# Depthwise convolution on TensorE with four taps packed in the contraction, from shifted copies made by on-chip DMAs

### Which function is being tuned?

```python
def conformer_conv(x, pw1_w, pw1_b, dw_w, dw_b, norm_g, norm_b, pw2_w, pw2_b):
    h = x @ pw1_w + pw1_b
    a, g = jnp.split(h, 2, axis=-1)
    h = a * jax.nn.sigmoid(g)
    h = lax.conv_general_dilated(          # depthwise, 31 taps, centred
        h, dw_w[:, None, :].astype(h.dtype), window_strides=(1,),
        padding=[(CONV_HALF, CONV_HALF)],
        dimension_numbers=('NWC', 'WIO', 'NWC'),
        feature_group_count=D_MODEL) + dw_b
    h = jax.nn.silu(layer_norm(h, norm_g, norm_b))
    return h @ pw2_w + pw2_b
```

### What does the change do?

Tiles 0 and 1 stay on VectorE; tiles 2 to 7 go to TensorE, none to GpSimd. For each TensorE tile the 128 channels are taken as four groups (j) of 32. Sixteen DMAs for each pair of tiles copy each group of `glu` four times, shifted by k = 0 to 3 columns, to partitions 32k to 32k+31 of `shifts`. One matmul then contracts 128 partitions, four taps of 32 channels, and writes 32 partitions of PSUM; eight of them add up 32 taps of one group, and four groups fill the 128 partitions of a bank. GpSimd writes the 128x32 tap matrices, four tiles ahead and two later. These DMAs stand in the queue between the last panels of the second pointwise product and those of the experts. VectorE's taps are unrolled. The variance is summed in 32-row parts, copied once, and finished by two matmuls. Three instead of two panels of the second pointwise product are rounded ahead of the mean. The tap weights come by more and smaller DMAs, and buffers of the module move and share space.

```diff
 
-DVE_EARLY, DVE_LATE, POOL_TILE, PE_TILES = (0, 1, 2), (4,), 3, (5, 6, 7)
-TAP_GROUP = 4
-EARLY_TAPS = 10
+DVE_TILES, PE_TILES = (0, 1), (2, 3, 4, 5, 6, 7)
+QUAD = 32
+SHIFTS = 4
+TAP_GROUPS = 8
+SHIFT_LEN = T + SHIFTS * TAP_GROUPS - SHIFTS
+TAP_RING = 4
 
...
 
+        conv = ExitStack()
+        shifted = sb("shifted", [P, len(PE_TILES) * SHIFTS * SHIFT_LEN], where=conv)
+        shifts = shifted[:, :].rearrange("p (m j u) -> p m j u", m=len(PE_TILES), j=SHIFTS)
+        cv_sq = shifted[:, 0:KT * T].rearrange("p (m t) -> p m t", m=KT)
+        pw2_b = shifted[:, len(PE_TILES) * SHIFTS * SHIFT_LEN - D:]
+        tap_mats = sb("tap_mats", [P, TAP_RING * SHIFTS * TAP_GROUPS * QUAD], where=conv)
+        tap_rows = tap_mats[0:TAP_GROUPS, 0:SHIFTS * D]
+        conv_rows = sb("conv_rows", [40, P], where=conv)
+        conv_cols = sb("conv_cols", [P, 40], where=conv)
+        taps = sb("taps", [P, 256], where=conv)
+        glu = sb("glu", [P, KT, T + 2 * HALF_TAPS + 2], where=conv)
+        cv = sb("cv", [P, KT, T], where=conv)
+        sig = cv[:, 4:8, :]
+        cv_var = sb("cv_var", [P, TT], where=conv)
+        cv_rstd = sb("cv_rstd", [P, TT], where=conv)
+        diag = sb("diag", [P, TT, P], where=conv)
+        own_rows = sb("own_rows", [32, len(DVE_TILES) * P], where=conv)
+        var_part = sb("var_part", [P, T], where=conv)
+        mean_w = sb("mean_w", [P, P], where=conv)
+        quad_w = sb("quad_w", [P, 1], where=conv)
...
+        CONV_BANK = (4, 5, 6, 7, 0, 1)
...
+            for half in range(3):
+                m = PE_TILES[2 * half]
+                sp.wait_ge(glu_done, m + 2)
+                if half == 2:
+                    sp.wait_ge(x_scaled, 3)
+                for j in range(SHIFTS):
+                    for k in range(SHIFTS):
+                        sp.dma_start(shifts[QUAD * k:QUAD * k + QUAD, 2 * half:2 * half + 2, j, :],
+                                     glu[QUAD * j:QUAD * j + QUAD, m:m + 2, k:k + SHIFT_LEN]
+                                     ).then_inc(shifts_in[half], 16)
 
             with sp.Fori(0, EXPERTS) as e:
                 load_ffn(N_MOE, e, moe_w_gate[0, bass.ds(e, 1)][0], moe_w_up[0, bass.ds(e, 1)][0],
...
             nc.gpsimd.memset(glu[:, :, :], 0.0).then_inc(pads_zero, 1)
-            nc.gpsimd.memset(tap_rows[:, :], 0.0).then_inc(pads_zero, 1)
+            nc.gpsimd.memset(tap_rows, 0.0).then_inc(pads_zero, 1)
+            nc.gpsimd.memset(own_rows[:, :], 0.0).then_inc(pads_zero, 1)
             nc.gpsimd.memset(mean_w[:, :], 1.0 / D).then_inc(pads_zero, 1)
-            pool.wait_ge(pads_zero, 2)
-            pool.dma_start(tap_rows[0:TAPS, :], conv_dw_w[0]).then_inc(conv_in, 16)
+            nc.gpsimd.memset(quad_w[:, :], 1.0 / QUAD).then_inc(pads_zero, 1)
+            pool.wait_ge(pads_zero, 3)
+            pool.dma_start(own_rows[0:TAPS, :], conv_dw_w[0][:, 0:len(DVE_TILES) * P]).then_inc(conv_in, 16)
+            by_quad = tap_rows.rearrange("g (m k c) -> g m k c", k=SHIFTS, c=QUAD)
+            last = TAP_GROUPS - 1
+            for k in range(SHIFTS):
+                rows = conv_dw_w[0][0:last * SHIFTS, :].rearrange("(g k) (m c) -> g k m c", k=SHIFTS, c=QUAD)
+                pool.dma_start(by_quad[0:last, :, k, :], rows[:, k, :, :]).then_inc(conv_in, 16)
+            for k in range(TAPS - last * SHIFTS):
+                row = last * SHIFTS + k
+                pool.dma_start(by_quad[last:last + 1, :, k, :],
+                               conv_dw_w[0][row:row + 1, :].rearrange("o (m c) -> o m c", c=QUAD)
+                               ).then_inc(conv_in, 16)
...
             load_norm(2, ln_mix_g[1], ln_mix_b[1])
 
+            def tap_matrices(t):
+
+                quads = consts[:, C_QUADS:C_QUADS + QUAD].unsqueeze(1).broadcast_to([P, SHIFTS * TAP_GROUPS, QUAD])
+                own = taps[:, 64 + 32 * t:96 + 32 * t].unsqueeze(2).broadcast_to([P, SHIFTS * TAP_GROUPS, QUAD])
+                at = (t % TAP_RING) * D
+                nc.gpsimd.tensor_tensor(tap_mats[:, at:at + D].rearrange("p (a c) -> p a c", c=QUAD), quads, own,
+                                        ALU.mult).then_inc(tap_mat_ready, 1)
+
+            pool.wait_ge(taps_ready, 2)
+            for t in range(TAP_RING):
+                tap_matrices(t)
+
             pool.wait_ge(xT_psum, 12)
             nc.gpsimd.tensor_scalar(X[:, :, :], X[:, :, :], ALPHA, None, ALU.mult).then_inc(x_scaled, 1)
             pool.wait_ge(x_scaled, 1)
-            pool.wait_ge(conv_in, 96)
+            pool.wait_ge(conv_in, 208)
             for tt in range(TT):
-                nc.gpsimd.tensor_tensor(X[:, tt, :], X[:, tt, :], pw2_b[:, :], ALU.add).then_inc(x_scaled, 1)
-
-            m = POOL_TILE
-            pool.wait_ge(taps_ready, 2)
-            pool.wait_ge(glu_done, 4)
-            nc.gpsimd.tensor_scalar(cv[:, m, :], glu[:, m, 0:T], taps[:, m, 0:1], conv_cols[:, 16 + m:17 + m],
-                                    ALU.mult, ALU.add).then_inc(conv_pool, 1)
...
+                nc.gpsimd.tensor_tensor(X[:, tt, :], X[:, tt, :], pw2_b, ALU.add).then_inc(x_scaled, 1)
+
+            for t in range(TAP_RING, len(PE_TILES)):
+                pool.wait_ge(conv_psum, t - TAP_RING + 1)
+                tap_matrices(t)
             pool.wait_ge(cvar_ready, 1)
             nc.gpsimd.tensor_tensor(cv_rstd[:, :], cv_var[:, :], minus_half[:, :], ALU.pow).then_inc(crstd_ready, 1)
...
 
+            for i in range(3):
+                round_panel(N_PW2 + i)
             for t, m in enumerate(PE_TILES):
-                def diagonal(i, tap, group):
...
+                act.wait_ge(conv_psum, t + 1)
+                nc.scalar.activation(cv[:, m, :], bank(CONV_BANK[t], 0, T), ACT.Identity,
                                      bias=conv_cols[:, 16 + m:17 + m]).then_inc(conv_act, 1)
             for i in range(4):
                 act.wait_ge(centred, i + 1)
                 nc.scalar.activation(cv_sq[:, 2 * i:2 * i + 2, :], cv[:, 2 * i:2 * i + 2, :],
                                      ACT.Square).then_inc(squared, 1)
-            round_panel(N_PW2 + 2)
             for i in range(4):
                 act.wait_ge(scaled, i + 1)
                 for m in (2 * i, 2 * i + 1):
...
+                n = len(DVE_TILES)
+                for tap in range(first_tap, taps_end):
+                    for i, m in enumerate(DVE_TILES):
+                        at = 32 * m + tap
+                        if tap == 0:
+                            ins = nc.vector.tensor_scalar(cv[:, m, :], glu[:, m, 0:T], taps[:, at:at + 1],
+                                                          conv_cols[:, 16 + m:17 + m], ALU.mult, ALU.add)
+                        else:
+                            dve.wait_ge(conv_dve, tap * n + i + 1 - n)
+                            ins = nc.vector.scalar_tensor_tensor(cv[:, m, :], glu[:, m, tap:tap + T],
+                                                                 taps[:, at:at + 1], cv[:, m, :], ALU.mult, ALU.add)
+                        ins.then_inc(conv_dve, 1)
 
             for n in range(N_PW1 + 2, N_PW1 + 5):
...
             dve.wait_ge(glu_done, 4)
-            convolve(0, 4)
+            convolve(0, 6)
             rest_panel(N_PW1 + 7)
-            convolve(4, EARLY_TAPS)
+            convolve(6, 18)
             gated(1)
-
...
+            convolve(18, TAPS)
...
-            rest_panel(N_PW2)
-            rest_panel(N_PW2 + 1)
+            for i in range(3):
+                rest_panel(N_PW2 + i)
             dve.wait_ge(mean_psum, 1)
...
+                nc.vector.tensor_tensor(cv[:, m, :], cv[:, m, :], by_token(2, 2), ALU.subtract).then_inc(centred, 1)
+            dve.wait_ge(var_parts, 1)
+            nc.vector.tensor_copy(var_part[:, :], bank(3, 0, T)).then_inc(var_part_ready, 1)
             dve.wait_ge(cvar_psum, 1)
             nc.vector.tensor_scalar(cv_var[:, :], psum[:, 5:8:2, 0], LN_EPS, None, ALU.add).then_inc(cvar_ready, 1)
             dve.wait_ge(crstd_ready, 1)
...
-            for m in range(KT):
-                last = nc.tensor.transpose(bank(1, 32 * m, 32 * m + 32), tap_rows[:, m * P:m * P + P],
-                                           ident[0:32, 0:32])
+            eye = ident[0:TAP_GROUPS, 0:TAP_GROUPS]
+            for m in DVE_TILES:
+                nc.tensor.transpose(bank(1, 32 * m, 32 * m + 32), own_rows[:, m * P:m * P + P], ident[0:32, 0:32])
+            for mj in range(SHIFTS * PE_TILES[0], SHIFTS * KT):
+                at = TAP_GROUPS * mj
+                last = nc.tensor.transpose(bank(1, at, at + TAP_GROUPS), tap_rows[:, P * mj:P * mj + P], eye)
             last.then_inc(conv_colsT, 1)
...
             pe.wait_ge(sig_done, 8)
-            for t, m in enumerate(PE_TILES):
-                pe.wait_ge(glu_done, m + 1)
...
+            def mean(tiles, start, stop):
+
+                for m in tiles:
+                    if m in PE_TILES:
+                        pe.wait_ge(conv_act, PE_TILES.index(m) + 1)
+                    else:
```

(113 more changed lines are left out.)

### Where does the old version spend its time?

The page is one execution under the profiler, slowest core; times in us unless marked ns, Lnnn a source line. Parts: engine busy times, 40 slices in busy tenths (PEclk is TensorE's granted clock), DMA queues, the critical chain, the costliest instruction groups (busy, mean ns, idle before and its releaser), DMA issues.

```text
span 1782.6 us, 21358 instructions
## 1 busy us (share of the span) xinstructions
PE 1650.4 (93%) x7593; PEld 1340.3 (75%) x7594; DVE 1263.7 (71%) x1018; ACT 981.1 (55%) x836; POOL 98.2 (6%) x110
## 2 busy tenths in 40 slices
PE   6789999987976999999997998999999999999996
PEld 5567888877865887888886786887887787787784
DVE  4774444468966887444445985987987987987987
ACT  3634334332833676334334775676676776776773
POOL 0110000036402000000000000000000000000000
PEclk9999999989978999999998999999999999999999
DMA  9245555543032998455544996898997997997991
GB/s 287 83 135 196 194 176 189 190 141 119 1 102 84 331 360 303 167 187 188 178 153 149 364 366 248 329 363 303 327 372 289 342 369 278 355 370 267 364 366 67
DMA packets 180729, 430.07 MB, mean 241 GB/s; under 512 B 6873, under 2 KB 7057, under 8 KB 180672
## 3 DMA queue, kind: packets, MB, share of 16 engines
q1 hardware_dynamic: 179136, 424.34, 66.8%
q0 software_dynamic: 1536, 4.91, 0.9%
HBM read 428.17 MB, written 1.05 MB: 241 GB/s over the span
## 4 chain that ended last, share of the span: by engine, by line
PE 77%; DVE 13%; issue 5%; ACT 3%; DVEq 1%; DMA 1%; ACTq 0%; POOL 0%; SPq 0%
PE psum L1022 25%; PE psum L1023 24%; PE psum L1024 24%; DVE w_lo L642 5%; ACT w_hi L438 2%; PE psum L1250 2%; PE psum L1222 1%; DVE y_acc L843 1%; DVE cv L898 1%; DVE hT_lo L778 1%; DMA raw<-in_attn_w_qkv_dram 1%; DVE probs L688 1%; DVE row_max L693 1%; DVE stats L738 0%; DVE cv L874 0%
## 5 line engine op out<-in xcount | busy, mean ns | idle before, releaser
L642 DVE TENSOR_TENSOR w_lo<-raw,w_hi 128x2048 fp32r<-128x2048 f32 x402 | 921.1, 2300 | 327.5 <-ACT w_hi L438 325.3
L438 ACT ACTIVATE w_hi<-raw 128x2048 fp32r<-128x2048 f32 x402 | 768.0, 1914 | 319.1 <-PE psum L1024 313.1
L1022 PE MATMUL psum<-w_hi,xg_hi 128*128 128x512 f32 x1008 | 406.8, 404 | 23.6 <-DVE w_lo L642 12.0
L1023 PE MATMUL psum<-w_lo,xg_hi 128*128 128x512 f32 x1008 | 399.8, 397 | 0.0
L1024 PE MATMUL psum<-w_hi,xg_lo 128*128 128x512 f32 x1008 | 399.7, 397 | 0.0
L1022 PE MATMUL psum<-w_hi,hT_hi 128*128 128x512 f32 x616 | 245.0, 398 | 13.1 <-DVE hT_lo L778 13.1
L1022 PEld LDWEIGHTS psum<-w_hi,xg_hi 128*128 128x128 f32 x1008 | 190.3, 189 | 73.0 <-DVE w_lo L642 17.5
L1023 PE MATMUL psum<-w_lo,hT_hi 128*128 128x512 f32 x616 | 243.9, 396 | 0.0
L1024 PE MATMUL psum<-w_hi,hT_lo 128*128 128x512 f32 x616 | 243.7, 396 | 0.0
L1024 PEld LDWEIGHTS psum<-w_hi,xg_lo 128*128 128x128 f32 x1008 | 190.1, 189 | 46.5
L1023 PEld LDWEIGHTS psum<-w_lo,xg_hi 128*128 128x128 f32 x1008 | 190.5, 189 | 43.0
(11 more groups left out here) (187 smaller groups left out, 1339.0 us busy)
## 6 DMA issues: line engine op xcount, KB each, us to landing
raw<-in_moe_w_gate_dram SPq DMA_DIRECT2D x114, 1024.0 KB, 5.2
raw<-in_moe_w_up_dram SPq DMA_DIRECT2D x112, 1024.0 KB, 5.4
raw<-in_moe_w_down_dram SPq DMA_DIRECT2D x112, 1024.0 KB, 5.1
raw<-in_ffn_w_gate_dram SPq DMA_DIRECT2D x14, 1024.0 KB, 5.1
raw<-in_ffn_w_up_dram SPq DMA_DIRECT2D x14, 1024.0 KB, 5.1
raw<-in_ffn_w_down_dram SPq DMA_DIRECT2D x14, 1024.0 KB, 4.7
raw<-in_conv_pw_w_dram SPq DMA_DIRECT2D x12, 1024.0 KB, 5.0
raw<-in_attn_w_qkv_dram SPq DMA_DIRECT2D x6, 1024.0 KB, 15.8
```

The costliest lines, as they stand in the source:

```text
L438: nc.scalar.activation(w_hi[:, n0 % SPLIT, :], raw[:, n0 % RAW, :], ACT.Copy).then_inc(hi_ready, 1)
L642: nc.vector.tensor_tensor(w_lo[:, n0 % SPLIT, :], raw[:, n0 % RAW, :], w_hi[:, n0 % SPLIT, :].bitcast(fp32), ALU.subtract).then_inc(lo_rea ...
L1022: nc.tensor.matmul(o, st[0], mv[0], start=start, stop=False)
L1023: nc.tensor.matmul(o, st[0], mv[1], start=False, stop=False)
```

### How fast was the old version?

| | |
|---|---|
| time, median of 3 | 1787.75 us (1786.24 to 1789.42) |
| the profiled execution: time, span | 1784.53 us, 1782.6 us |
| mean granted TensorE clock | 0.972 |
| busy: PE, DVE, ACT, POOL | 93%, 71%, 55%, 6% |
| chain that ended last: PE, DVE, issue, ACT | 77%, 13%, 5%, 3% |

### What was predicted before the run?

VectorE was taken to set the stage's end at 500.27 us; afterwards 434.3 + 27 matmuls + 4 waiting + 4.5 means and copies gives 470, 30 us saved, plus 3 in the variance, about 33: 1756 us, range 1744 to 1774.

### Faster or slower?

The kernel now needs 2.2% more time.

| | before | after |
|---|---|---|
| time, median | 1787.85 us | 1826.15 us (1825.21 to 1827.05) |
| ratio to before, 95% interval | | 1.0218 [1.0206, 1.0230] |
| the profiled execution: time, span | 1784.53, 1782.6 us | 1827.05, 1825.2 us |
| centring of the convolution starts | 500.27 us | 480.77 us |
| last cast of the first gathered tokens (`xg_lo`) starts | 568.44 us | 546.22 us |

The account below looks back on a forecast made before the run.

Parts of the forecast that it names:

- The ring of weight panels: Weight panels ahead of the experts: refilled long before these start, so little of the gain is lost; about 33 us stay.
- The strongest rival named: Convolution on TensorE: column groups run one after another, 82 us from 434.3, centring near 521, about 1805 us; slower had 0.10.
- VectorE no longer sets the end of the stage: Convolution: VectorE's 62 taps, about 0.4 us each without GpSimd's, end near 450, with three panels near 457.
- Six tiles on TensorE in 27 us: Convolution: 192 matmuls of 256 columns, three column groups at a time, 27 us; 82 one by one, 20.5 with four.
- Copies landed by 451, 4 us of waiting: Shifted copies: last start at 439, two rounds of 1.16 MB land by about 451, TensorE waits some 4 us.
- TensorE free at 434.3, gating at 437.7: Before the convolution: TensorE ends the first pointwise product at about 434.3 us; VectorE's second gating starts near 437.7, not 443.2.
- GpSimd's absence as a gain for VectorE: VectorE's taps: with no GpSimd taps beside them, about 0.4 us each instead of 0.85.
- 30 us saved up to the centring, 3 in the variance: End of the convolution: centring at 470 us against 500.3, 30 us saved; variance wait of 5.95 us about 3 us shorter.

### Why was the prediction wrong?

The forecast was 1756 us, faster, with a chance of 0.88. Measured was 1826.15 us against 1787.85, ratio 1.0218.

**The main cause.** The changed kernel fetches the code of its expert loop anew in every expert, on TensorE, ScalarE and VectorE, and stands still for it: 70.8 us in eight gaps of up to 10.9 on TensorE, 67.7 us in eight of up to 9.9 on ScalarE, and, with these two put back, 48.6 us in six of up to 8.4 on VectorE. The change altered the number of instructions ahead of the loop (TensorE's loop now starts at its instruction 5212 instead of 4564, ScalarE's at 286 instead of 342, VectorE's at 433 instead of 423), and with it the place of the loop against the blocks in which code is fetched. With 120, 56 and 67 idle instructions (waits on a semaphore long reached) ahead of the first products on TensorE, ScalarE and VectorE, and nothing else changed, the kernel took 1770.20 us, 56 us less, and 0.9% under the kernel before (ratio 0.9914, 0.9898 to 0.9931). With 118 instead of 67 on VectorE it took 1800.94 us: it is the place that counts, and not the idling. The other way round, 136 and 72 idle instructions on TensorE and ScalarE made the kernel before 60 us slower, and ten on VectorE alone 26 us. The trace of the changed kernel shows where the time goes, with a gap of 10.66 us on TensorE and 9.93 us on ScalarE at the head of an expert and 78 code packets between 1120 and 1740 us where before there were none.

**The step that failed.** "The ring of weight panels is refilled long before the experts start, so little is given back." It put the loss behind the changed stage at about nothing, and looked for one only in the data, not in the experts' own code. The experts took 64.8 us more, 1279.0 instead of 1214.2. The strongest rival named was also the wrong one: column groups that run one after another.

**VectorE no longer sets the end of the stage.** Right. Its taps fell to 0.40 us (9.58 us for 24) without a busy GpSimd, and it waited 13.7 us for the mean. It had finished its panels at 467 us and not at 457: the gating was 8.6 us late, and the last 26 taps took 12.58 us, 0.48 each, beside GpSimd's last two tap matrices.

**Six tiles on TensorE in 27 us**, with three column groups at a time. Right in kind and too high. No run shows three groups at a time; 27 us was the author's choice between one and four. The three pairs took 7.11, 9.00 and 7.11 us, 23.2 in all. At full clock that is 0.111 us a matmul against 0.43 for a full one, so by the rate all four groups ran together. The middle pair took 1.9 us more: it followed 8.8 us in which TensorE waited for copies, and the granted clock was 0.50 for its first 3.2 us. Four groups of 256 columns gave 3.9 times the rate.

**Copies landed by 451, 4 us of waiting.** Mis-sized. Behind the late gating the last 32 copies started at 447 us and not at 439, and their price was taken from a 1 MB load. The 16 copies of a round each moved 71 KB, and the issuing queue took 21 us for the last 32 of them (447 to 468 us), 0.66 us each. TensorE waited 8.8 and 1.9 us, 10.7 in all, the second time until 469.8 us.

**TensorE free at 434.3, gating at 437.7.** Mis-sized: they came near 442.9 and at 446.3. 1.1 us were there already before the stage. The rest came from GpSimd's tap matrices: while it wrote them, two rests of weight panels took VectorE 16.16 us instead of 8.54. With the matrices written later, in a kernel that had idle instructions on three engines too, the two took 8.75 us instead of 16.22, and the kernel 1794.73 us instead of 1800.94. The prediction had counted GpSimd's absence as a gain for VectorE and not its new work as a loss. VectorE took 7.62 us more beside 7.53 us of new work on GpSimd.

**30 us saved up to the centring, 3 in the variance.** 19.5 us and 2.7 to 3.4 us: the centring came at 480.8 and not at 470. The start was 8.6 us late and the waiting 6.7 us longer, and the matmuls took 3.8 us less than forecast, together 11.5 us, against 10.8 measured. The stage's gain was 22.2 us of the 33 forecast. With the idle instructions that stop the fetching, the gain of the whole kernel was 15.4 us (1770.20 against 1785.59). About 2 us of the difference to 22.2 are the idle instructions (the experts start at 548.4 instead of 546.2 us); in the experts that kernel still takes 4.5 us more than the kernel before, and the cause of these is open. So 1770.20 lies inside the forecast range of 1744 to 1774, but with less than half the gain forecast.

### What carries over to other kernels?

Where a kernel has a long hardware loop behind straight code, an edit ahead of the loop can cost time in the loop without touching it (here 26 us with VectorE's loop moved, 60 with TensorE's and ScalarE's): look at the packets of kind "instruction" in the loop's stretch and at "issue" at its head before judging the edit itself. A kernel whose loop runs without fetching code may stand close to the edge: ten instructions on VectorE were enough here. It is worth trying more than one place: the changed kernel's VectorE loop lost the same at three places and nothing at a fourth. And price small on-chip copies by what the queue needs to issue them (0.66 us each here, for 71 KB), not by their bytes.

### What did the runs show of the hardware?

- TensorE's code came in packets of 16 KB on one queue (38 in 620 us, 0.62 MB), in straight code one for 256 instructions (six between 185 and 354.4 us of the kernel before, with TensorE busy all the while); that of ScalarE and VectorE in packets of 8 KB on a second (40, 0.33 MB). Putting TensorE's loop back emptied the first queue in that stretch, ScalarE's and VectorE's took 20 packets each from the second.
- The losses of the engines overlap. The changed kernel took 1826 us with all three loops refetched, 1822 to 1823 with two, 1802 with VectorE's alone and 1770 with none: the last one put right brings the most.
- VectorE's loop of 283 instructions ran without fetching code when it started at VectorE's instruction 500, and was refetched at 433, 423 and 551, in the changed kernel; in the kernel before it ran without fetching at 423 and was refetched at 433. Block boundaries some 128 instructions apart fit the fetches that were read (131 between two of them), to about five instructions. Where exactly the limit lies was not settled.
- Four column groups of 32 in fp32, 256 columns, ran at 0.111 us a matmul, 3.9 times the rate of full-width ones at 0.43 us.
- After 8.8 us of waiting TensorE's granted clock was 0.50 from 458.8 to 462 us, 0.85 from 462 to 464.5 and 1.00 after that; the 64 matmuls in this stretch took 9.00 us instead of 7.11.
